# Memory norms in the first sweep's last tile, and units without gates in its closing slots

## The edit

The four memory blocks become a twenty-first "tile" of norms: they are loaded, normed and transposed in the last tile's slots, by the code of all other norms, into hnT. The tail dictionary places the first slots of `plan_b` (here 17: four mk, four mv, two with two kv units each, four q, three mq) into sweep A's closing slots, one in each from the third on. In a slot a unit stands ahead of the chunk steps. Every engine waits at the first closing slot (`wait_tokens`) for the projections, norms and prepared weights. The tiles are laid out so that what these units write lies over wf, xin and the bg tiles, which are done by then; qT lies over u, and the first q unit waits for the convolutions. The bias table (alibi) is loaded into oT and cast at x0.

```diff
         with ExitStack() as sweep_a:
-            cmat_f = sb("cmat_f", [128, 3, 128], F32, sweep_a)
             wf = sb("wf", [128, 12, KC, 128], BF16, sweep_a)
             hnT = sb("hnT", [128, 8, KC, 128], BF16, sweep_a)
             xin = sb("xin", [128, 2, D], F32, sweep_a)
+            bg_in = sb("bg_in", [128, 2, 1024], F32, sweep_a)
+            bg_out = sb("bg_out", [128, 2, 1024], BF16, sweep_a)
             u = sb("u", [128, 15, 516], BF16, sweep_a)
...
         wring = sb("wring", [128, 4, 4096], BF16)
         hnB = sb("hnB", [128, 4, KC, 128], BF16)
         zs = sb("zs", [128, 6, D], BF16)
         hnL = sb("hnL", [128, KC, 128], BF16)
+        E = sb("E", [128, 16, 128], BF16)
+        mkT = sb("mkT", [128, 2, 4, NMEM], BF16)
+        mvaug = sb("mvaug", [128, 2, 2, 4, 129], BF16)
...
         def blocks_of(p):
+            if p == len(AT):
+                return [("memory", m) for m in reversed(range(len(MEMB)))]
             si, ti = AT[p]
...
+        early = min(n_slots - n_feat - 2, 2 * len(MEMB) + len(dense_of(-1)) - 16)
+        tail = {n_feat + 2 + i: plan_b[slot_starts[i]:slot_starts[i + 1]] for i in range(early)}
+        plan_rest = plan_b[slot_starts[early]:]
...
+        def wait_tokens(e):
+            e.wait_ge(*p_feat.at(n_feat - 1))
+            e.wait_ge(*p_dt.at(len(AT) - 1))
+            e.wait_ge(*a_hn.at(len(norm_of) - 1))
+            e.wait_ge(*v_bg.all())
+            for s in d_bgout + d_hnst:
+                e.wait_ge(*s.all())
...
         def sp_sweep_a(e):
             sp_setup(e)
             for j in range(n_slots):
                 p, si, ti, cb = slot_a(j)
-                if j < n_feat and p + 1 < len(AT):
+                if j == n_feat:
+                    wait_tokens(e)
+                    sp_group(e, 0)
+                    sp_group(e, 1)
+                    e.dma_start(out=gmq_bc[:], in_=gmq_d.partition_broadcast(128)).then_inc(*d_gm("q"))
+                    e.dma_start(out=kt[:], in_=gmk_d.partition_broadcast(128)).then_inc(*d_gm("k"))
+                    for ob in range(4):
+                        sp_hn_back(e, ob)
+                if j < n_feat:
...
+                for stage in tail.get(j, []):
+                    sp_stage(e, stage)
...
         def pe_sweep_a(e):
...
-                if j < n_feat and p + 1 < len(AT) and cb in (1, 3, 5, 7):
+                if j < n_feat and cb in (1, 3, 5, 7):
                     pe_norm(e, 4 * p + 4 + cb // 2)
...
+                for stage in tail.get(j, []):
+                    pe_stage(e, stage)
                 for step in chunk_steps.get(j, []):
                     pe_chunk_a(e, *step)
...
         def dve_sweep_a(e):
...
+                for stage in tail.get(j, []):
+                    dve_stage(e, stage)
                 for step in chunk_steps.get(j, []):
                     dve_chunk_a(e, *step)
...
         def pe_unit(e, u):
...
             if kind in ("mk", "mv"):
-                src = oT[:, MEMB.index((si, blk))]
+                n = norm_no["memory", MEMB.index((si, blk))]
+                src = hnT[:, norm_slot(n)]
...
-        def pe_memory(e, m):
-            e.wait_ge(*a_hn.at("m", m))
-            for h in range(2):
-                e.wait_ge(*T[h].free_for("hn", "m", m))
-                for k in range(8 * h, 8 * h + 8):
-                    ins = e.transpose(out=pv[:, k, :], in_=oall[:, k * 128:(k + 1) * 128], identity=identb)
-                ins.then_inc(*p_hnT("m", m, h))
...
         def pe_sweep_b(e):
-            e.wait_ge(*g_par.at("aug"))
-            e.wait_ge(*v_par.at("alibi"))
-            for m in range(len(MEMB)):
-                pe_memory(e, m)
-            for stage in plan_b:
...
+            for stage in plan_rest:
+                pe_stage(e, stage)
```

More of the change, by code:

```diff
@@ L208, in build_program @@
             hn = sb("hn", [128, D], BF16, sweep_a)
-            bg_in = sb("bg_in", [128, 2, 1024], F32, sweep_a)
-            bg_out = sb("bg_out", [128, 2, 1024], BF16, sweep_a)
+            cmat_f = sb("cmat_f", [128, 3, 128], F32, sweep_a)
             dq = sb("dq", [128, 3, 4, 5, 32], F32, sweep_a)
@@ L230, in build_program @@
         hnL = sb("hnL", [128, KC, 128], BF16)
-        qT = sb("qT", [128, 8, 512], BF16)
-        mqT = sb("mqT", [128, 6, 512], BF16)
+        E = sb("E", [128, 16, 128], BF16)
+        mkT = sb("mkT", [128, 2, 4, NMEM], BF16)
+        mvaug = sb("mvaug", [128, 2, 2, 4, 129], BF16)
+        sq = sb("sq", [128, 512], F32)
+        qn = sb("qn", [128, 2, 512], BF16)
+        yo = sb("yo", [128, 512], F32)
+        kt = sb("kt", [128, 128], F32)
+        gmq_bc = sb("gmq_bc", [128, 128], F32)
+        ssn = sb("ssn", [128, 2, 8], F32)
+        rstdn = sb("rstdn", [128, 2, 8], F32)
         kT = sb("kT", [128, 12, 128], BF16)
         vaug = sb("vaug", [128, 12, 2, 65], BF16)
+        mqT = sb("mqT", [128, 6, 512], BF16)
+        qT = sb("qT", [128, 8, 512], BF16)
         oT = sb("oT", [128, 5, KC, 128], BF16)
@@ L238, in build_program @@
         X = sb("X", [128, 2, 16, 128], BF16)
-        E = sb("E", [128, 16, 128], BF16)
         PT = sb("PT", [128, 2, 3, 512], BF16)
@@ L242, in build_program @@
         CBm = sb("CBm", [128, 2, 2, 128], BF16)
-        yo = sb("yo", [128, 512], F32)
         yg = sb("yg", [128, 1024], F32)
@@ L248, in build_program @@
         res = sb("res", [128, 4, 512], F32)
-        mkT = sb("mkT", [128, 2, 4, NMEM], BF16)
-        mvaug = sb("mvaug", [128, 2, 2, 4, 129], BF16)
         alibi_b = sb("alibi_b", [128, 6, 512], BF16)
[L252 to L257, removed]
         den = sb("den", [128, 4, 4], F32)
@@ L293, in build_program @@
         d_gm = sig("d_gm", 16)
-        d_xm = [sig(f"d_xm{i}", 16) for i in range(2)]
         d_w = [sig(f"d_w{i}", 16) for i in range(4)]
@@ L360, in build_program @@
         AT = [(si, ti) for si in range(nseg) for ti in range(segs[si][0] // 512 - 1, -1, -1)]
+        MEMB = [(si, mb) for si in range(nseg) for mb in range(2)]
         def blocks_of(p):
+            if p == len(AT):
+                return [("memory", m) for m in reversed(range(len(MEMB)))]
             si, ti = AT[p]
@@ L376, in build_program @@
         norm_no = {}
-        for p_ in range(len(AT)):
+        for p_ in range(len(AT) + 1):
             for key_ in blocks_of(p_):
@@ L471, in build_program @@
         waiting = []
+        slot_starts = []
         def put_slot(units, steps):
+            slot_starts.append(len(plan_b))
             global_ntr = list(waiting)
@@ L484, in put_slot @@
                     waiting.append(unit)
-        MEMB = [(si, mb) for si in range(nseg) for mb in range(2)]
         for kind_ in ("mk", "mv"):
@@ L563, in sp_x @@
                     e.wait_ge(*a_hn.at(n - 2))
-                e.dma_start(out=xin[:, n % 2, :], in_=xs[si][b * 128:(b + 1) * 128, :]).then_inc(*d_x[n % 2](n))
+                rows = mems[MEMB[b][0]][MEMB[b][1] * 128:(MEMB[b][1] + 1) * 128, :] if si == "memory" else xs[si][b * 128:(b + 1) * 128, :]
+                e.dma_start(out=xin[:, n % 2, :], in_=rows).then_inc(*d_x[n % 2](n))
         def sp_wf(e, cb):
@@ L618, in sp_hn @@
             si, b = norm_of[n]
-            if b <= own[si]:
+            if si != "memory" and b <= own[si]:
                 e.wait_ge(*T[0].at("hn", n))
@@ L859, in act_sweep_a @@
                 p, si, ti, cb = slot_a(j)
-                ahead = j < n_feat and p + 1 < len(AT)
+                ahead = j < n_feat
                 if ahead and cb in (0, 2, 4, 6):
@@ L872, in act_sweep_a @@
                     act_exps(e, p)
+                if j == n_feat:
+                    wait_tokens(e)
+                for stage in tail.get(j, []):
+                    act_stage(e, stage)
                 for step in chunk_steps.get(j, []):
@@ L999, in dve_sweep_a @@
                     dve_dt(e, p)
+                if j == n_feat:
+                    wait_tokens(e)
+                    e.wait_ge(*d_gm.all())
+                    e.tensor_tensor(out=gmq_bc[:], in0=gmq_bc[:], in1=kt[:], op=ALU.mult).then_inc(*v_par("memory gains"))
+                    e.wait_ge(*v_par.at("memory gains"))
+                for stage in tail.get(j, []):
+                    dve_stage(e, stage)
                 for step in chunk_steps.get(j, []):
@@ L1042, in pool_sweep_a @@
                     e.memset(onesf, 1.0).then_inc(*g_par("ones"))
-                if j < n_feat and p + 1 < len(AT) and cb in (0, 2, 4, 6):
+                if j < n_feat and cb in (0, 2, 4, 6):
                     pool_norm(e, 4 * p + 4 + cb // 2)
@@ L1046, in pool_sweep_a @@
                     pool_u(e, j)
+                if j == n_feat:
+                    wait_tokens(e)
+                    e.memset(vaug[:, :, :, 64:65], 2.0)
+                    e.memset(mvaug[:, :, :, :, 128:129], 2.0).then_inc(*g_par("aug"))
+                for stage in tail.get(j, []):
+                    pool_stage(e, stage)
         def unit_psum(u):
@@ L1059, in oT_of @@
```

(155 more changed lines are left out.)

## The program it belongs to

```python
def layer(x, mem, ...):
    hn = rms_norm(x, norm_g)
    xbc, z_ssd, dt_raw, q, k, v, z_att, mq, z_mem = split_cols(hn @ w_in, IN_SIZES)
    xbc = silu(centred_dwconv(xbc, conv_w, conv_b))             # 1536 channels, 5 taps
    xs, Bm, Cm = split_cols(xbc, (1024, 256, 256))
    dt = softplus(dt_raw + dt_bias)
    y_f = ssd_scan(xs, dt[:, :, 0], A[0], Bm, Cm)               # chunks of 128 tokens
    y_b = ssd_scan(reversed ...)[:, ::-1]
    o_ssd = rms_norm((y_f + y_b + d_skip * xs) * silu(z_ssd), ssd_norm_g)
    o_att = window_attention(rms_norm(q), rms_norm(k), v, sink) * silu(z_att)
    mk, mv = split_cols(rms_norm(mem, mem_norm_g) @ w_mem_kv, (512, 512))
    o_mem = softmax_attention(rms_norm(mq), rms_norm(mk), mv) * silu(z_mem)
    return x + concat([o_ssd, o_att, o_mem]) @ w_out
```

## Baseline

| what | value |
|---|---|
| time, median of 3 runs | 3726.7 us (3725.72 to 3831.73) |
| the profiled execution | 3727.75 us, span of its slowest core 3725.9 us |
| spans of the 8 cores | 3695.5 to 3725.9 us |
| TensorE busy | 3285.6 us, 88% |
| VectorE (DVE) busy | 2000.3 us, 54% |
| chain that ended last | PE 69%, DVE 10%, DMA 8%, issue 7%, ACT 4% |
| norm transposes, L665, x1280 (80 norms) | 90.0 us busy, 91.1 us idle before them |
| load of half a weight group (wring<-wb, 1024 KB) | 8.4 us from issue to landing |

### Its profile

How to read it: one execution, slowest core, us unless ns; L and a number is a source line. 1 busy time by engine, 2 the same in 40 slices (tenths; PEclk the granted TensorE clock), 3 DMA queues, 4 the chain that set the end, 5 groups by cost and what they waited for, 6 DMA issues and landing times.

```text
span 3725.9 us, 65767 instructions; the slowest of 8 cores (3695.5 to 3725.9 us)
## 1 busy us (share of the span) xinstructions
PE 3285.6 (88%) x20658; PEld 1643.4 (44%) x20658; DVE 2000.3 (54%) x3478; ACT 1464.2 (39%) x2211; POOL 511.1 (14%) x1109
## 2 busy tenths in 40 slices
PE   3899999998997892598899989999999999999987
PEld 1454555444444441344444444444444444444433
DVE  3255653455546536236565556555665556655663
ACT  3666665655565541212323332232323333233330
POOL 1111110111110100111020211111020211111011
PEclk9999999999998995798999999999999999999989
DMA  7487782445449605442464755657464655646445
GB/s 219 155 231 216 238 242 97 152 177 181 162 145 239 215 10 204 152 149 83 175 196 150 219 166 184 200 172 206 172 209 151 218 172 172 222 167 220 158 158 170
DMA packets 174218, 663.93 MB, mean 178 GB/s; under 512 B 50880, under 2 KB 51392, under 8 KB 123712
## 3 DMA queue, kind: packets, MB, share of 16 engines
q1 hardware_dynamic: 161088, 617.78, 51.5%
q0 software_dynamic: 12800, 41.95, 3.0%
HBM read 507.22 MB, written 152.44 MB: 177 GB/s over the span
## 4 chain that ended last, share of the span: by engine, by line
PE 69%; DVE 10%; DMA 8%; issue 7%; ACT 4%; SPq 1%; POOL 1%; DVEq 0%; ACTq 0%; POOLq 0%
PE psY L1198 33%; PE psA L680 15%; PE psA L692 4%; DMA bg_in<-w_big 3%; DVE rec_a L939 3%; PE psY L1196 2%; DMA res<-x 2%; PE psA L1226 2%; PE psA L1225 2%; PE psT L665 1%; DMA y<-res 1%; PE psT L1306 1%; PE psT L727 1%; DVE Sa L961 1%; PE psY L702 1%
## 5 line engine op out<-in xcount | busy, mean ns | idle before, releaser
L1198 PE MATMUL psY<-wring,hnB 128*128 128x512 bf16 x4096 | 947.8, 387 | 8.3 <-DVE kt L1537 4.8
L680 PE MATMUL psA<-hnT,wf 128*128 128x512 bf16 (+1 forms) x3584 | 828.6, 386 | 14.7 <-ACT u L790 13.4
L1198 PEld LDWEIGHTS psY<-wring,hnB 128*128 128x128 bf16 x4096 | 399.9, 99 | 476.9 <-issue 47.0
L1198 PE MATMUL psY<-wring,oT 128*128 128x512 bf16 x2432 | 561.0, 385 | 2.5 <-issue 1.9
L680 PEld LDWEIGHTS psA<-hnT,wf 128*128 128x128 bf16 x3584 | 352.3, 100 | 430.0 <-issue 59.7
L1198 PEld LDWEIGHTS psY<-wring,oT 128*128 128x128 bf16 x2432 | 236.0, 99 | 278.9 <-issue 23.2
L692 PE MATMUL psA<-u,Dw 128*128 128x512 bf16 x1100 | 279.3, 386 | 6.0 <-ACT cv L799 6.0
L1401 ACT ACTIVATE sq<-psY 128x512 f32<-128x512 f32 x160 | 95.5, 597 | 466.8 <-PE psY L1198 466.8
L1505 DVE SCALAR_TENSOR_TENSOR zs<-sq,psY 128x512 bf16<-128x512 f32 x160 | 109.9, 687 | 257.2 <-ACT sq L1401 257.2
L1510 DVE TENSOR_TENSOR res<-psY,res 128x512 f32<-128x512 f32 x160 | 110.5, 691 | 253.5 <-PE psY L1198 207.9
L790 ACT ACTIVATE u<-psA 128x512 bf16<-128x512 f32 (+1 forms) x224 | 131.7, 588 | 241.3 <-PE psA L680 240.8
(11 more groups left out here) (157 smaller groups left out, 4265.8 us busy)
## 6 DMA issues: line engine op xcount, KB each, us to landing
wring<-wb SPq DMA_DIRECT2D x215, 1024.0 KB, 8.4
xin<-x SPq DMA_DIRECT2D x80, 1024.0 KB, 6.7
rec<-ck_st SPq DMA_DIRECT2D x40, 1472.0 KB, 10.3
bg_in<-w_big SPq DMA_DIRECT2D x100, 512.0 KB, 7.1
ck_st<-rec_a SPq DMA_DIRECT2D x40, 1088.0 KB, 4.4
res<-x SPq DMA_DIRECT2D x160, 256.0 KB, 7.0
y<-res POOLq DMA_DIRECT2D x160, 256.0 KB, 5.9
wb<-bg_out SPq DMA_DIRECT2D x100, 256.0 KB, 5.8
```

What stands on the lines that cost most here:

```text
L680: ins = e.matmul(psA[j % 2][:, 0:n * 128].rearrange("p (s n) -> p s n", n=128), lhsT=wf[:, cb, k, :], rhs=hnT[:, s0:s0 + n, k, :], start=k ...
L1198: ins = e.matmul(psum, lhsT=src[:, k, :], rhs=wring[:, halves[k // 8] % 4, k % 8 * 512:(k % 8 + 1) * 512], start=k == 0, stop=k == KC - 1)
```

## Expected

The seam between the sweeps, not either steady state, was taken to set the time: 142 us leave the path, 17, 85, 20 and 4 come back, about 16 us gained. Predicted 3710 us, range 3662 to 3748.

## On the chip

Change in run time: -0.41%.

With the change the kernel took 3713.5 us against 3724.6 before (medians of all 8 runs each); the ratio is 0.9959, with a 95% interval of 0.9943 to 0.9976. Some runs were some per cent longer, with a lower clock on the cores of one die; the ratios and the traces here leave them out. So the change brings about 15 us: no change by 2%, but a measurable gain.

What follows compares the result with a forecast made beforehand.

Steps and rivals of the forecast that it cites:

- Gap and units: Seam between sweeps: 68 us of gap disappear and 74 us of units leave sweep B, 142 us on the path.
- The closing slots: Sweep A's last slots: units alternating with chunks add about 85 us, bursts starting at a slow clock about 20 more.
- alternation: Closing slots: units and chunk states take turns on two psY banks; two slots take 21 us instead of 9.2, about 85 over the tail.
- The wait for most of a second unit: Closing slots: DVE, after a whole unit and the POOL wait, also waits for most of the second unit; no separate size.
- The clock: Closing slots: TensorE, busy under half the time at granted clock 0.59, starts each burst of units slow, about 20 us more.
- The feared case: Clock stays at half through the whole tail: each unit takes 7.2 us, some 40 us more, time 3750; slower: chance 0.03.
- The start: Start of the moved units in sweep A's tail: the first unit waits some 8 us for its weights.
- The end: After the tail's units: a few us go to the last stores, 4 in the sum.
- The norms: Sweep A's last tile: four more norms cost about 9 us on the path.
- units that do overlap the chunk work: Closing slots: if units overlapped DVE's chunk work, the time would be about 3660 us; faster: chance 0.10.

## Looking back

### Why the prediction was right

The prediction was 3710 us, no change by 2%; the kernel took 3713.5. The main cause: the change closes a gap of 68 us and takes 74 us of units out of the second sweep, and pays nearly all of it back, because the units stretch the first sweep's closing slots from 73 to 165 us. With the norms moved but no unit in the closing slots the kernel took 3668.3 us, 0.9849 of before; with the whole change 3713.5, 0.9959. The placing of the units alone thus costs some 41 us by the two ratios.

Point by point, on one core's trace:

- **Gap and units.** The prediction put what leaves the path at 142 us. From the last state add to the first gate the trace has 151.7 us before and 10.2 after, 141.5 less. Right.
- **The closing slots.** It forecast 85 us of alternation and 20 of clock, 105 in all; 91.9 were measured. The mechanism was that units and chunk states share two PSUM banks, so that TensorE and DVE take turns. The rounds with two normed units took 23.4 us, forecast as 21, and both halves of the turn are in the trace: in one of them TensorE waited 8.6 us for the state add, and DVE 7.0 us for the unit. The wait for most of a second unit, also in the forecast, was not there: the second unit ran while DVE waited for POOL and scaled the first. The prediction named the banks as the whole reason for the turns, and they are a part: with the chunk states in two idle banks the slots took 135.4 us, 29.6 less. Of the 92 us, then, some 30 are the banks, with some 6 of clock in them; 23 are simply DVE's work on the units (busy 67.2 us before, 90.0 after), which the prediction did not price by itself; the other 39 or so are idle time of DVE that stays when the banks are apart. There the trace shows TensorE waiting 30 us for the scaled rows of a unit, whose transpose stands ahead of the next chunk's transposes in its queue, and DVE 20 us for the squares of units and 17 us for POOL. That part is read from waits, which overlap, and was not taken away by itself.
- **The clock.** Units that open a burst took 4.5 to 6.4 us where the next took 3.6, about 14 us in all within the closing slots; 20 were forecast. The feared case, a clock at half throughout (3750 us), did not come: the mean granted clock of the slots was 0.76, against 0.61 in the shorter slots before. The units that opened a burst behind a state add ran at a mean granted clock of 0.54 to 0.64, beginning at 0.50, and the next units at 1.00. The Trainium skill, in "TensorE: Matmul & The Clock Gate", Part 1, says that the gate has two states, 1.2 GHz when idle and 2.4 GHz when busy; the trace agrees, with a unit of 6.39 us at a mean of 0.54 ahead of one of 3.62 at 1.00.
- **Start and end.** The start was put at 8 us, for the first unit's weights, and came to 20.0. Two things that the prediction left out stand in it: DVE stood 23.8 us for two small vectors that were queued behind 4 MB of weights, and then it had the first unit to scale ahead of the first chunk. Neither is the whole: with the vectors asked for first the start gave back 4.4 us, and with the units put back into the second sweep it was still 11.7 us longer than before. The end was put at 4 us, for the last stores, and came to 12.2. No run shows a cost of the stores; TensorE stood 8.6 us for the second weight group of the gates, queued behind 5.1 MB of other loads, and with that group loaded ahead of them the end gave back 10.0 us. The Trainium skill, in "DMA: Bandwidth & Descriptors", under queues, rings and completion order, says that each DMA engine takes a queue's descriptors in ring order; the trace agrees: asked for first, the vectors held DVE for 11.2 us instead of 23.8.
- **The norms.** 9 us were forecast for the four norms in the last tile; the two last tiles took 7.4 us longer.

So the terms put back were 126 us forecast (17 + 85 + 20 + 4), against 131.5 measured; start and end were too small by 20 us, the closing slots and norms too large by 15. The predicted 3710 us is near the measured time partly because these cancel. For units that do overlap the chunk work the prediction gave 3660 us, without a sum; with the banks apart, where they overlap it in part, the kernel took 3679.9 us.

### What to carry to other kernels

Idle time of one engine at a seam is room only for work that does not pass through the engine that is full there: TensorE was busy for 28.5 of the 73.1 us of the closing slots, but DVE for 67.2. Each unit needs one of the two PSUM banks of the chunk states and a place in the engines' queues, and all but the value units need DVE. Before work is moved into such a stretch, write down one round of it in program order on each engine, with every bank hand-over, and add it up. Price the parts of a change one by one: here the simpler half, the norms moved and the units left where they were, took 3668.3 us, and brought more than three times what the whole brought (some 56 us against 15).

### What the runs showed of the hardware

Two things I had not expected. Two vectors of 512 bytes a partition, asked for behind four loads of 1 MB on one queue, kept DVE waiting for 23.8 us, 12.6 us longer than the same loads asked for first. DVE could use them some 15 us after they were asked for, against 6 us when they went ahead of those loads. And a TensorE that waits 7 to 9 us between bursts pays for it at the head of each one: 16 matmuls of 128x512 took 5.5 to 6.4 us there, at a mean granted clock of 0.54 to 0.64, and 3.6 behind it, at 1.00.
